# A mixture-of-experts layer on one core: another order of blocks and weight buffers, and a last stage that sums on TensorE

**Profile.** The page is one execution under the profiler, slowest core; times in us unless marked ns, Lnnn a source line. Parts: engine busy times, 40 slices in busy tenths (PEclk is TensorE's granted clock), DMA queues, the critical chain, the costliest instruction groups (busy, mean ns, idle before and its releaser), DMA issues.

```text
span 1144.2 us, 12614 instructions
## 1 busy us (share of the span) xinstructions
PE 1004.2 (88%) x4354; PEld 503.6 (44%) x4355; DVE 476.7 (42%) x1137; ACT 227.8 (20%) x416; POOL 242.9 (21%) x138
## 2 busy tenths in 40 slices
PE   4898877999899998999999899979969999997930
PEld 2344535777444544444444444434424444443310
DVE  0347857777265743333323233313222333232116
ACT  2124434555300201111111111101101111111001
POOL 1036767000000010212122122111211221122113
PEclk9899989999999998999999999989989999999975
DMA  9914425400300485899999899989998699998225
GB/s 369 386 75 171 174 86 227 188 2 1 118 19 37 165 323 237 274 402 375 380 390 383 299 327 400 394 342 396 353 363 337 214 315 410 398 387 319 83 38 203
DMA packets 55910, 296.37 MB, mean 259 GB/s; under 512 B 12066, under 2 KB 12322, under 8 KB 28834
## 3 DMA queue, kind: packets, MB, share of 16 engines
q1 hardware_dynamic: 31940, 199.02, 43.2%
q10 hardware_dynamic: 8928, 62.92, 13.3%
q0 software_dynamic: 14976, 33.59, 11.8%
HBM read 280.79 MB, written 35.65 MB: 277 GB/s over the span
## 4 chain that ended last, share of the span: by engine, by line
PE 57%; DMA 26%; DVE 9%; issue 3%; ACT 2%; another core or an unknown queue 1%; SPq 1%; POOL 0%; POOLq 0%; DVEq 0%; ACTq 0%
DMA ring<-in_w_up_dram 15%; PE psum L1075 15%; PE psum L1216 9%; PE psum L1081 6%; PE psum L1051 5%; DMA xres<-in_w_up_dram 4%; DVE stat L1354 4%; PE psum L1234 3%; PE psum L980 3%; PE psum L941 3%; PE psum L992 3%; PE psum L1004 3%; PE psum L1192 3%; DMA xm<-h_rows,gidx 3%; DMA ring<-in_w_in_dram 1%
## 5 line engine op out<-in xcount | busy, mean ns | idle before, releaser
L1075 PE MATMUL psum<-ring,lnr 128*128 128x512 f32 x384 | 171.6, 600 | 0.0
L587 POOL DMA_INDIRECT acc_rows<-xm,sidx x52 | 82.8, 1593 | 278.9 <-DVE sidx L1677 248.4
L1665 DVE SCALAR_TENSOR_TENSOR pmix<-psum,iw,pmix 128x256 f32<-128x256 f32 x52 | 25.1, 484 | 272.0 <-ACT pmix L830 272.0
L1216 PE MATMUL psum<-ring,lnr 128*64 128x512 f32 x384 | 112.8, 632 | 18.6 <-DMA ring<-in_w_up_dram 18.6
L1075 PEld LDWEIGHTS psum<-ring,lnr 128*128 128x128 f32 x384 | 72.2, 193 | 82.1 <-issue 82.1
L1684 DVE TENSOR_TENSOR xm<-psum,joint 128x1024 f32<-128x1024 f32 x52 | 63.7, 1225 | 98.9 <-PE psum L1081 66.9
L813 ACT ACTIVATE lnr<-psum 128x512 f32<-128x512 f32 x104 | 56.4, 595 | 231.3 <-PE psum L1192 231.3
L541 POOL TENSOR_TENSOR joint<-ring,joint 128x4096 f32<-128x4096 f32 x8 | 72.9, 9110 | 105.0 <-ACT ring L690 105.0
L830 ACT ACTIVATE pmix<-psum 128x256 f32<-128x256 f32 x52 | 19.9, 383 | 361.7 <-PE psum L1075 216.2
L1081 PE MATMUL psum<-kq,vr 128*128 128x512 f32 x160 | 73.4, 601 | 0.0
L1216 PEld LDWEIGHTS psum<-ring,lnr 128*64 128x64 f32 x384 | 35.8, 145 | 72.2 <-issue 69.2
(11 more groups left out here) (251 smaller groups left out, 1456.5 us busy)
## 6 DMA issues: line engine op xcount, KB each, us to landing
ring<-in_w_gate_dram SPq DMA_DIRECT2D x44, 1024.0 KB, 17.8
ring<-in_w_up_dram SPq DMA_DIRECT2D x44, 1024.0 KB, 41.5
kq<-in_w_down_dram ACTq DMA_DIRECT2D x28, 1024.0 KB, 10.9
ring<-in_w_down_dram ACTq DMA_DIRECT2D x20, 1024.0 KB, 11.4
ring<-in_w_mod_dram SPq DMA_DIRECT2D x8, 2048.0 KB, 7.3
joint<-in_w_gate_dram SPq DMA_DIRECT2D x10, 1024.0 KB, 19.7
joint<-in_w_up_dram SPq DMA_DIRECT2D x10, 1024.0 KB, 34.4
xres<-in_w_gate_dram SPq DMA_DIRECT2D x10, 1024.0 KB, 20.9
```

The source lines that it names most:

```text
L587: nc.gpsimd.indirect_dma_start(out=acc_rows, out_offset=bass.IndirectOffsetOnAxis(ap=sidx[:, i % 2:i % 2 + 1], axis=0), in_=ysb[i % 2], in ...
L1075: last = mm(PS[bank].rearrange("p (u f) -> p u f", u=2), lhs(c), w[:, :, c, :], start=(c == 0), stop=(c == DC - 1))
L1216: last = mm(PS[i % 2][r, :].rearrange("p (u f) -> p u f", u=2), x[:, P * c + HALF * h:P * c + HALF * h + HALF], w[h][:, :, c, :], start=(c ...
```

**Old kernel.**

- median of 3 runs: 1146.41 us (1145.63 to 1147.15)
- the profiled execution: 1145.99 us, its span 1144.2 us
- TensorE matmuls: 1004.2 us busy, 88% of the span
- VectorE, ScalarE, GpSimd: 42%, 20%, 21%
- moved by DMA: 296.37 MB, mean 259 GB/s; the fullest of the 40 slices of the span has 410 GB/s
- granted TensorE clock, mean: 0.947 of full speed

**Task.**

```python
def reference(x, c, ctx, ...):
    ...
        x_mid = layer_norm(ALPHA * x + g1 * mix_l, ln1_g[i], ln1_b[i])
        ffn_l = moe_ffn(x_mid * (1.0 + sc2) + sh2, w_router[i], router_bias[i], w_gate[i], w_up[i],
                        w_down[i], ws_gate[i], ws_up[i], ws_down[i])
        x_new = layer_norm(ALPHA * x_mid + g2 * ffn_l, ln2_g[i], ln2_b[i])
...
def moe_ffn(h, w_router, router_bias, w_gate, w_up, w_down, ws_gate, ws_up, ws_down):
    ...
    _, idx = lax.top_k(sel, TOP_K)
    wts = jnp.take_along_axis(scores, idx, axis=1)
    wts = wts / jnp.sum(wts, axis=-1, keepdims=True) * ROUTED_SCALE
    ...
    def expert_block(out, blk):
        tok, wr, e = blk
        rows = xpad[tok]
        y = (jax.nn.silu(rows @ w_gate[e]) * (rows @ w_up[e])) @ w_down[e]
        return out.at[tok].add((y * wr[:, None]).astype(out.dtype)), None
    ...
    shared = (jax.nn.silu(xt @ ws_gate) * (xt @ ws_up)) @ ws_down
    return (routed[:T] + shared).reshape(B_, L, D)
```

**Modification.** The blocks get another order: a pair in front, the blocks of each group of large experts right behind one another and in the first half, then a regular pattern of one pair and two whole blocks. A load takes the buffer that is freed first instead of buffer j modulo 6. TensorE waits for the shared expert's rows (`sh_y`) only ahead of the first `gate_up`. Scatters of whole blocks address only the first half of `acc_rows`, so that the second half can be read back when the last pair has been added. In the last stage SyncE issues the reads of the first half as soon as all scatters are done, TensorE sums both halves in PSUM by products with the identity, and statistics and scaling read PSUM; GpSimd has no part in it.

```diff
@@ -78,31 +78,49 @@
 CAPS = [3 * HALF] * FIXED + [4 * HALF, 3 * HALF, 3 * HALF] + [P] * PLAIN + [HALF] * (E - FIXED - WIDE - PLAIN)
 
 
+ORDER = "CFCBBCBBXCBBCBBY" + "CBB" * 10 + "B"
+
+
 def block_table():
 
-    wide = [((2, 0), (2, 1)), ((2, 2), (2, 3)), ((3, 0), (3, 1)), ((4, 0), (4, 1)), ((3, 2), (4, 2))]
-    plain = [((p, 0), (p, 1)) for p in range(FIXED + WIDE, FIXED + WIDE + PLAIN)]
-    pairs = [((p, 0), (p + 1, 0)) for p in range(FIXED + WIDE + PLAIN, E, 2)]
-    singles = plain[:9] + wide[:2] + plain[9:20] + wide[2:] + plain[20:]
-    blocks = [((0, 0), (0, 1)), ((1, 0), (1, 1)), ((0, 2), (1, 2))]
-    placed = 0
-    for i, single in enumerate(singles):
-        while placed < len(pairs) and placed * len(singles) <= i * len(pairs):
-            blocks.append(pairs[placed])
-            placed += 1
-        blocks.append(single)
+    def one(pos, unit=0):
+        return [(pos, unit), (pos, unit + 1)]
+
+    groups = {"F": [[one(0), [(0, 2), (1, 2)], one(1)]], "X": [[one(2), one(2, 2)]], "Y": [[one(3), [(3, 2), (4, 2)], one(4)]]}
+    groups["B"] = [[one(p)] for p in range(FIXED + WIDE, FIXED + WIDE + PLAIN)]
+    groups["C"] = [[[(p, 0), (p + 1, 0)]] for p in range(FIXED + WIDE + PLAIN, E, 2)]
+    blocks = []
+    for kind in ORDER:
+        blocks += groups[kind].pop(0)
+    assert not any(groups.values())
     return blocks
+
+
+def buffer_table(count):
+
+    free = sorted(range(E), key=lambda j: (LAST_USE[j], j))
+    buf, freed_by, turn = list(range(count)), [None] * count, [1] * count
+    for j in range(count, E):
+        k = free[j - count]
+        assert k < j
+        buf.append(buf[k])
+        freed_by.append(LAST_USE[k])
+        turn.append(turn[k] + 1)
+    return buf, freed_by, turn
 
 
 BLOCKS = block_table()
 NB = len(BLOCKS)
-LOADS = []
+LAST_PAIR = max(i for i, blk in enumerate(BLOCKS) if blk[0][0] != blk[1][0])
+LOADS = list(range(FIXED))
 for _blk in BLOCKS:
     for _pos, _ in _blk:
         if _pos not in LOADS:
             LOADS.append(_pos)
 LAST_USE = [max(i for i, blk in enumerate(BLOCKS) if pos in (blk[0][0], blk[1][0])) for pos in LOADS]
 NGU, NDN = 6, 6
+GU_BUF, GU_FREED, GU_TURN = buffer_table(NGU)
+DN_BUF, DN_FREED, DN_TURN = buffer_table(NDN)
 
 C_ID, C_IOTA, C_UT, C_IDM, C_SLOT, C_EXP, C_ADJ, C_DST = 0, 128, 704, 832, 836, 837, 838, 839
 NCONST = 840
...
@@ -215,7 +233,8 @@
         mixA = xm[:, 1024:4096].rearrange("p (c t) -> p c t", c=6)
         mixP = pmix[:, :].rearrange("p (c t) -> p c t", c=2)
         lnA = xm[:, 0:1024]
-        acc_b = [ring[:, 8192 + D * t:8192 + D * t + D] for t in range(NT)]
+        acc_a = [xm[:, D * t:D * t + D] for t in range(NT)]
+        acc_b = [xres[:, D * t:D * t + D] for t in range(NT)]
         xg = [xm[:, 0:1024], xm[:, 1024:2048], cm[:, 0:1024], att[:, 0:1024]]
         ysb = [xm[:, 2048:3072], xm[:, 3072:4096]]
         cmT = cm[:, :].rearrange("p (c t) -> p c t", c=DC)
...
@@ -343,14 +362,17 @@
 
         block = ctx.enter_context(nc.Block())
 
-        def uses(i, slots):
-
-            return [(LOADS.index(pos) % slots, LOADS.index(pos) // slots + 1) for pos in
-                    dict.fromkeys(pos for pos, _ in BLOCKS[i])]
-
-        def weights_of(i, tiles):
-
-            return [tiles[LOADS.index(pos) % len(tiles)] for pos, _ in BLOCKS[i]]
+        def uses(i, buf, turn):
+
+            return [(buf[LOADS.index(pos)], turn[LOADS.index(pos)]) for pos in dict.fromkeys(pos for pos, _ in BLOCKS[i])]
+
+        def weights_of(i, tiles, buf):
+
+            return [tiles[buf[LOADS.index(pos)]] for pos, _ in BLOCKS[i]]
+
+        def last_block(b, buf):
+
+            return LAST_USE[max(j for j in range(E) if buf[j] == b)]
 
         def whole(i):
 
...
@@ -442,14 +464,14 @@
                 sp.dma_start(dn_flat[e], down_v[e]).then_inc(ld_dn[e], 16)
 
             def load_gu(j):
-                g = gu_flat[j % NGU]
+                g = gu_flat[GU_BUF[j]]
                 ex = sp.value_load(perm_i[0:1, LOADS[j]:LOADS[j] + 1], min_val=0, max_val=E - 1)
-                sp.dma_start(g[:, 0:2048].rearrange("p (o n) -> p o n", o=1), gate_v[bass.ds(ex, 1)].rearrange("o p n -> p o n")).then_inc(ld_gu[j % NGU], 16)
-                sp.dma_start(g[:, 2048:4096].rearrange("p (o n) -> p o n", o=1), up_v[bass.ds(ex, 1)].rearrange("o p n -> p o n")).then_inc(ld_gu[j % NGU], 16)
+                sp.dma_start(g[:, 0:2048].rearrange("p (o n) -> p o n", o=1), gate_v[bass.ds(ex, 1)].rearrange("o p n -> p o n")).then_inc(ld_gu[GU_BUF[j]], 16)
+                sp.dma_start(g[:, 2048:4096].rearrange("p (o n) -> p o n", o=1), up_v[bass.ds(ex, 1)].rearrange("o p n -> p o n")).then_inc(ld_gu[GU_BUF[j]], 16)
 
             def load_dn(j):
                 ex = sp.value_load(perm_i[0:1, LOADS[j]:LOADS[j] + 1], min_val=0, max_val=E - 1)
-                sp.dma_start(dn_flat[j % NDN].rearrange("p (o n) -> p o n", o=1), down_v[bass.ds(ex, 1)].rearrange("o p n -> p o n")).then_inc(ld_dn[j % NDN], 16)
+                sp.dma_start(dn_flat[DN_BUF[j]].rearrange("p (o n) -> p o n", o=1), down_v[bass.ds(ex, 1)].rearrange("o p n -> p o n")).then_inc(ld_dn[DN_BUF[j]], 16)
 
             sp.wait_ge(sc_done, 1 + NT)
             sp.dma_start(acc_rows[SEQ:2 * SEQ, :].rearrange("(t p) d -> p t d", p=P), xrow).then_inc(x_stored, 16)
...
@@ -468,11 +490,15 @@
 
 
             for j in range(NGU, E):
-                sp.wait_ge(gu_mm, LAST_USE[j - NGU] + 1)
+                sp.wait_ge(gu_mm, GU_FREED[j] + 1)
                 load_gu(j)
-            sp.wait_ge(gu_mm, LAST_USE[E - NGU] + 1)
+            sp.wait_ge(gu_mm, last_block(4, GU_BUF) + 1)
             sp.dma_start(ln2[:, 0:D], row_bcast("ln2_g", 0, D)).then_inc(ld_ln2, 16)
             sp.dma_start(ln2[:, D:2 * D], row_bcast("ln2_b", 0, D)).then_inc(ld_ln2, 16)
+            sp.wait_ge(gu_mm, last_block(5, GU_BUF) + 1)
+            sp.wait_ge(scattered, 16 * (LAST_PAIR + 1))
+            for t in range(NT):
+                sp.dma_start(acc_b[t], acc_rows[SEQ + P * t:SEQ + P * t + P, :]).then_inc(f_b, 16)
             n_over = []
             over_count(sp, n_over)
 
...
@@ -507,10 +533,11 @@
             each_part(sp, n_over, part)
 
 
-            sp.wait_ge(f_st, 1)
+            sp.wait_ge(scattered, 16 * NB)
+            with sp.If(n_over[0] > 0):
+                sp.wait_ge(f_st, 1)
             for t in range(NT):
-                sp.dma_start(xm[:, D * t:D * t + D], acc_rows[P * t:P * t + P, :]).then_inc(f_acc[t], 16)
-                sp.dma_start(acc_b[t], acc_rows[SEQ + P * t:SEQ + P * t + P, :]).then_inc(f_acc[t], 16)
+                sp.dma_start(acc_a[t], acc_rows[P * t:P * t + P, :]).then_inc(f_acc[t], 16)
             for t in range(NT):
                 sp.wait_ge(f_out, t + 1)
                 sp.dma_start(out[0, P * t:P * t + P, :], xm[:, D * t:D * t + D]).then_inc(f_stored, 16)
...
@@ -584,9 +611,10 @@
                 if i:
                     pool.wait_ge(scattered, 16 * i)
                 pool.sem_inc(row_moves, 1)
-                nc.gpsimd.indirect_dma_start(out=acc_rows,
+                rows = SEQ if whole(i) else 2 * SEQ
+                nc.gpsimd.indirect_dma_start(out=acc_rows[0:rows, :],
                                              out_offset=bass.IndirectOffsetOnAxis(ap=sidx[:, i % 2:i % 2 + 1], axis=0),
-                                             in_=ysb[i % 2], in_offset=None, bounds_check=2 * SEQ - 1, oob_is_err=False,
+                                             in_=ysb[i % 2], in_offset=None, bounds_check=rows - 1, oob_is_err=False,
                                              compute_op=ALU.add).then_inc(scattered, 16)
 
             for t in range(NT):
...
@@ -627,24 +655,15 @@
                     pool.sem_inc(ov_turn, 1)
                 pool.wait_ge(ov_y, j + 2)
                 pool.sem_inc(row_moves, 1)
-                nc.gpsimd.indirect_dma_start(out=acc_rows,
+                nc.gpsimd.indirect_dma_start(out=acc_rows[0:SEQ, :],
                                              out_offset=bass.IndirectOffsetOnAxis(ap=sidx[:, 0:1], axis=0),
-                                             in_=ysb[0], in_offset=None, bounds_check=2 * SEQ - 1, oob_is_err=False,
+                                             in_=ysb[0], in_offset=None, bounds_check=SEQ - 1, oob_is_err=False,
                                              compute_op=ALU.add).then_inc(ov_scat, 16)
             each_part(pool, n_over, part)
             with pool.If(n_over[0] > 0):
                 pool.wait_ge(ov_scat, n_over[0] * 16)
                 pool.sem_inc(row_moves, 1)
-            nc.gpsimd.memset(gidx[:, 0:1], 0).then_inc(f_st, 1)
-
-
-            for t in range(1, NT, 2):
-                pool.wait_ge(f_acc[t], 32)
-                nc.gpsimd.tensor_tensor(xm[:, D * t:D * t + D], xm[:, D * t:D * t + D], acc_b[t], ALU.add).then_inc(f_sum, 1)
-            for t in range(1, NT, 2):
-                pool.wait_ge(f_norm, t + 1)
-                pool.wait_ge(ld_ln2, 32)
```

(73 more changed lines are left out.)

**Outcome.** Run time went down by 1.3%.

The changed kernel takes 1129.90 us, median of 4 runs (1125.93 to 1130.63), beside 1146.02 us for the kernel before: a ratio of 0.9867 (95% interval 0.9834 to 0.9900). The profiled execution took 1129.76 us, its span is 1127.9 us. The change made the kernel 16 us faster, where 40 us were forecast; 1129.9 us lies above the range of 1096 to 1124 us.

What follows compares the result with a forecast made beforehand. The prediction took TensorE to set the pace, with weight transfers close behind; weights 22, clock 5, front 5 and tail 8 us summed to 40 us saved, so 1106 us, range 1096 to 1124 us.

Steps and rivals of the forecast that it cites:

- Weights: Waits for weights before pair blocks: buffers freed about four whole blocks ahead leave 10 of 31.7 us standing, 22 us saved.
- 5 us for the clock: TensorE in the block stage: the lowered clock after each weight wait goes too, an estimated 5 us in all.
- the demand of the regular pattern: DMA at the pair-rich end: the new order asks for about 410 GB/s, reached only by the page's best slices.
- Front: Ahead of the first block: the wait for shared rows moves behind two rows of transposes that run inside it, 5 us.
- Tail: From the last scatter to the span's end, 35 us: the new last stage saves net 8 us.
- the branches off the chain: In the tail: the ladder of overflow branches leaves the chain, 4 us.
- half of the bytes read ahead: In the tail: half of the accumulator bytes are read beforehand; no size of its own within the net 8 us.
- TensorE's sums: In the tail: GpSimd's sums become TensorE's; no size of its own within the net 8 us.
- The rival in the prediction: Block stage: scatters' round trip exceeds a block's 11.8 us by 1 us over 52 blocks, about 1150 us; chance of slower 0.04.

**Why the prediction was wrong: TensorE was not the only limit of the block stage.**

The change made the kernel 16 us faster (1146.0 to 1129.9 us, ratio 0.9867, interval 0.9834 to 0.9900) where 40 us were forecast. The measured gain has two sources. One is the new last stage: from the last scatter to the end the profile has 27.7 us where it had 35.3 us, and with the new last stage alone, order and buffers as before, the kernel took 1135.7 us beside 1146.5 us. The other is the block stage, 11.4 us shorter in the profiles. Which of the two is larger is not settled: by the medians it is the last stage (10.8 us of 16), by the profiles the block stage. The rest of the forecast gain did not come for two reasons. The new order and buffers hardly changed how early the loads that TensorE waits for are issued. And the block stage has more to move than the DMA engines can move in TensorE's time, and the change moves the same bytes: with half of each down weight left out of the transfers, and gate and up loads, buffers and order untouched, all waits for weights vanished and the kernel took 1089.9 us.

1. **Weights, 22 us forecast with 5 us for the clock; the step that failed.** It said that the waits before pair blocks come from buffers freed one or two blocks ahead of the need, and that a lead of about four whole blocks everywhere would take two thirds of them away. The waits went only from 31.7 to 25.1 us; with fuller clock and all else the stage gave 11.4 us in place of 27. The lead was misjudged. Counted on the tables of both kernels, in whole blocks between the block that frees a buffer and the first block that uses the new load, the 58 loads of before have a lead of 1 and of 2 once each, and both of these are for whole blocks, at which TensorE never waited for weights. In the trace all seven waits of before, and all four after, stand behind the second load of a pair block, whose buffer came free three whole blocks ahead; the first product came 40 to 52 us after its issue. The new order has three blocks there again, in 22 of 58 loads (21 before), and the mean lead went from 3.6 to 3.8 blocks. The longest wait of each kernel, with the issue of its load (start us, us, engine, line, and in brackets the idle time before with its releaser; first before, then after):

```profile
805.05 0.38 SPq L448 DMA_DIRECT2D xres<-in_w_up_dram  x1
...
856.05 1.09 PE L1216 MATMUL psum<-joint,lnr 128*64 128x512 f32 x1 [10.49 <-DMA xres<-in_w_up_dram]
```

```profile
828.25 0.82 SPq L470 DMA_DIRECT2D ring<-in_w_up_dram  x1
...
880.07 1.98 PE L1235 MATMUL psum<-ring,lnr 128*64 128x512 f32 x4 [9.24 <-DMA ring<-in_w_up_dram]
```

   That a load takes so long is the transfers' part. The forecast had the demand of the regular pattern (about 410 GB/s) and set it beside the fullest slices of the page. The queue rows price the mix: weights move at 402 GB/s, gathered and scattered rows at 248 GB/s, both together in this pattern at 371 GB/s. One pair and two whole blocks need an estimated 39.1 us of all DMA engines and 35.2 us of TensorE. Measured from pair block to pair block in the regular pattern, the changed kernel takes 39.0 us on average, and 35.2 us with half of the down weights left out. TensorE waited at four pair blocks, 3 to 9 us each time. What a longer lead could still win is not tested: no run had more than six buffers. From 800 to 1040 us the DMA engines were 93% to 97% busy, so an estimated 13 us of their time were unused.

   The 5 us for the clock had no sound source. They were read from matmuls per busy us in two stretches (269 in 67.8 us, 346 in 80 us), but the stretches hold unlike mixes of instructions: with half of the down weights left out, 80 us at the full granted clock held 318 matmuls, 8% fewer than the 346 at the same clock before.

2. **What the order and the buffers did.** With the new last stage in all four, the new order with buffers in turn took 1132.2 us, the old order with buffers by release 1133.8 us, both together 1129.9 us, neither 1135.7 us. These differences are near the spread of the runs, and the ratios to the kernel before (0.9893, 0.9916, 0.9867, 0.9893) show no gain of either alone; in the profiles the block stage takes 672.1, 671.7, 663.9 and 675.1 us. That the first free load may start after block 0 had no measurable value: with the leading pair moved behind the first large experts the kernel took 1129.0 us. Nor had large experts in the first half: with them moved to the second half it took 1124.4 us.

3. **Front, 5 us forecast, nothing came.** The step moved TensorE's wait for the shared rows behind two rows of transposes, and took it that these could then run inside the wait. The first could. But its result is copied by ScalarE, whose program has the store of the last shared row ahead of that copy, and that store waits for the same sum. In this stretch of the timeline after the change (start us, us, engine, line, and in brackets the idle time before with its releaser) the copy comes directly behind it:

```profile
430.90 5.28 ACTq L813 DMA_DIRECT2D acc_rows<-xm  x2
...
434.60 1.23 DVE L1601 TENSOR_TENSOR xm<-psum,joint 128x1024 f32<-128x1024 f32 x1 [3.47 <-DMA acc_rows<-xm]
...
436.23 1.09 ACT L832 ACTIVATE lnr<-psum 128x512 f32<-128x512 f32 x2 [12.30 <-DVE xm L1601]
```

   TensorE's second row of transposes waited 5.7 us for that copy, where it had waited 5.1 us for VectorE before. From VectorE's second shared row to the first expert product it is 17.5 us after and 17.6 us before.

4. **Tail, 8 us forecast, 7.6 us in the profile of the changed kernel and 8.8 us with the tail alone.** The net was right, and its terms were at work: the branches off the chain (5 us; 4 forecast), half of the bytes read ahead (the read on the chain took 3.2 us in place of 6.3), TensorE's sums, and as price all eight passes of the last multiplication and addition on VectorE, which are now the end of the chain (1114.9 to 1124.5 us). A price that the forecast did not name is that more of the statistics now lie on the chain: 6.0 us (1108.9 to 1114.9) in place of 2.9.

5. **The rival in the prediction, scatters that take more than a block, did not come.** Their median from issue to landing was 10.9 us, 11.0 us before. Its price was also added up wrong: 1 us over 52 blocks on top of 1106 us is 1158 us, not about 1150. The waits for gathered rows went from 4.3 to 6.6 us, but with the new last stage alone they were 6.2 us too, so this is not shown to come from the fuller queues.

The Trainium skill's page "DMA: Bandwidth & Descriptors", section "Queues, rings and completion order", says that each DMA engine takes turns between the queue rows that have work. The profile after agrees with that: a 1 MB load of down weights on its own queue lands after 10.8 us, one of up weights on the fuller queue, where it stands behind its gate load, after 29.2 us, and it was always the up weights that TensorE waited for:

```profile
ring<-in_w_up_dram SPq DMA_DIRECT2D x44, 1024.0 KB, 29.2
...
ring<-in_w_down_dram ACTq DMA_DIRECT2D x20, 1024.0 KB, 10.8
```

(Loads by the page after; the last number is the median from issue to landing in us.) The same page, section "Bandwidth", gives each core about 358 GB/s when both cores of an HBM domain stream, and more to a core alone. Here one core runs, its weight queues moved 402 GB/s of busy time and its fullest slice shows 402 GB/s, which agrees. The estimates above take the price of each queue from its own row.

What stays open: what a lead of more than three blocks for a pair's second load would win with the same bytes; how the 8.5 us between the idle time named (30.5 us) and the 39.0 us that the block stage lost with half of the down weights left out divide between the clock and the rest; how the 16 us divide between the last stage and the block stage, and between order and buffers; and whether large experts late are a gain clear of noise.

**What to carry to other kernels.**

Before giving a wait for weights to the time of issue, price the stretch on both sides: from the queue rows take us of the DMA engines per MB for each kind of transfer, sum them over one period of the pattern, and compare with the busy engine's period. If transfers cost more, fewer bytes are what helps (here 39.1 against 35.2 us, and 40 us of the kernel's time with half of the down weights left out). Before giving the waits to short leads, look up in the trace which load each wait stands behind and how early it was issued: here the two loads with short leads were never waited for. When a wait is moved on one engine, look down the in-order programs of the engines between for the same semaphore.

**What the runs showed that was not expected.**

Gathers and scatters of 4 KB rows cost the DMA engines 1.6 times as much for a byte as the weight loads (135 us for 33.6 MB, against 651 us for 261.9 MB). And a DMA share that is already 0.96 says nothing on who waits: at 0.96 TensorE was busy for 80 of 80 us with half of the down weights left out, and at 0.97 for 66 of 80 us with all of them.
